# The RWKV head-pair loop, written out as straight programs on four engines

## The edit

On TensorE, ScalarE, VectorE and GpSimd the loop over pairs becomes a Python loop: the body is emitted eight times with constant indices and constant wait values. `own`, VectorE's chain of waits on its own instructions, counts on without the base that a loop needs. TensorE's `carry_wait()`, an increment of a semaphore (`carried`) that no engine waits for, is dropped from the body; it is taken out of 13 lines, each behind a wait. `ada_turn` kept its own only for a register index and so loses it in this part. SyncE's loops stay. The order of instructions on each engine is unchanged.

```diff
@@ gpsimd
-            with pool.Fori(0, KA) as j:
-                jj = bass.ds(j, 1)
+            for j in range(KA):
+                jj = slice(j, j + 1)
@@ scalar
-            with act.Fori(0, KA - 2) as j:
-                rwkv(j, True, True)
-            rwkv(KA - 2, True, False)
-            rwkv(KA - 1, False, False)
+            for j in range(KA):
+                rwkv(j, j < KA - 1, j < KA - 2)
@@ vector
-                if not isinstance(j, int) or j < KA - 1:
+                if j < KA - 1:
                     mix_pair(j, 1)
...
-            with dve.Fori(0, KA - 2) as j:
-                own.enter(j, 19)
-                rwkv(j, True, True)
-            own.leave(KA - 2)
-            rwkv(KA - 2, True, False)
-            rwkv(KA - 1, False, False)
+            for j in range(KA):
+                rwkv(j, j < KA - 1, j < KA - 2)
@@ tensor
                 pe.wait_ge(forms_decayed, j + 1)
                 pe.wait_ge(bonus_done, j + 1)
                 v_ = rkv[:, 2, :]
-                carry_wait()
...
-            with pe.Fori(0, KA - 1) as j:
-                rwkv(j, True)
-            rwkv(KA - 1, False)
+            for j in range(KA):
+                rwkv(j, j < KA - 1)
```

## The computation

```python
def step(s, inp):
    r_t, w_t, k_t, v_t, kk_t, a_t = inp
    s_kk = jnp.einsum('bhvk,bhk->bhv', s, kk_t)
    s = (s * w_t[:, :, None, :] - s_kk[..., None] * (kk_t * a_t)[:, :, None, :]
         + v_t[..., None] * k_t[:, :, None, :])
    return s, jnp.einsum('bhvk,bhk->bhv', s, r_t)
...
y_h = (y_h - mu) * lax.rsqrt(var + LNX_EPS)
bonus = jnp.sum((r_h * k_h * p['rwkv_rk']).astype(f32), axis=-1, keepdims=True) * v_h.astype(f32)
o_a = (y_a.astype(x.dtype) * g) @ p['w_proj_a']
```

## Baseline

| what | value |
|---|---|
| time, median of 3 runs | 2592.49 us (2588.3 to 2596.87) |
| the profiled execution | 2591.11 us, span 2589.3 us |
| TensorE products busy | 2395.9 us, 93% |
| VectorE busy | 1125.4 us, 43% |
| ScalarE busy | 966.6 us, 37% |
| GpSimd busy | 105.3 us, 4% |
| chain that ended last | PE 81%, DVE 6%, DMA 5%, issue 3% |
| instructions | 51891 |
| DMA queue q8, kind instruction | 124 packets, 2.03 MB |

### One profiled run, no edit

The page is one execution under the profiler, slowest core; times in us unless marked ns, Lnnn a source line. Parts: engine busy times, 40 slices in busy tenths (PEclk is TensorE's granted clock), DMA queues, the critical chain, the costliest instruction groups (busy, mean ns, idle before and its releaser), DMA issues.

```text
span 2589.3 us, 51891 instructions
## 1 busy us (share of the span) xinstructions
PE 2395.9 (93%) x19850; PEld 2088.3 (81%) x19850; DVE 1125.4 (43%) x1805; ACT 966.6 (37%) x1403; POOL 105.3 (4%) x224
## 2 busy tenths in 40 slices
PE   6799999999999999976788899979999999999997
PEld 2299977878778787644556699979999999999996
DVE  1343444353443544425233355465545455544435
ACT  1133343333333333323434233344555545433332
POOL 0000010000000000000000000000101000000000
PEclk8999999999999999967888799989999999999998
DMA  9955455655556556553688544535555555555543
GB/s 275 309 176 164 142 154 168 193 174 177 172 167 189 169 177 179 175 176 106 234 292 315 204 158 156 159 96 169 162 166 167 162 166 166 163 168 166 164 154 92
DMA packets 327428, 461.01 MB, mean 178 GB/s; under 512 B 37633, under 2 KB 208915, under 8 KB 326803
## 3 DMA queue, kind: packets, MB, share of 16 engines
q1 hardware_dynamic: 319645, 450.39, 55.1%
q10 hardware_dynamic: 7634, 8.38, 1.0%
HBM read 442.83 MB, written 15.86 MB: 177 GB/s over the span
## 4 chain that ended last, share of the span: by engine, by line
PE 81%; DVE 6%; DMA 5%; issue 3%; ACT 2%; SPq 2%; POOL 0%; DVEq 0%; ACTq 0%; POOLq 0%
PE ps L1899 76%; DMA raw<-in_w_ada 4%; PE ps L2425 3%; DVE srow L1759 0%; DVE smg L1751 0%; DVE wlo L1371 0%; ACT whi L915 0%; ACT kT L915 0%; DVE srow L1749 0%; DVE sq L1381 0%; PE ps L2444 0%; SPq L694 0%; DVE smg L1760 0%; PE ps L2341 0%; DMA prow<-in_conv_w 0%
## 5 line engine op out<-in xcount | busy, mean ns | idle before, releaser
L915 ACT ACTIVATE whi<-raw 128x1024 fp32r<-128x1024 f32 x496 | 524.7, 1058 | 886.6 <-PE ps L1899 859.6
L1899 PE MATMUL ps<-hhi,whi 128*128 128x288 f32 x2752 | 839.9, 305 | 13.9 <-DVE hlo L1415 12.6
L1899 PE MATMUL ps<-hhi,wlo 128*128 128x288 f32 x2752 | 816.4, 297 | 0.0
L1899 PE MATMUL ps<-hlo,whi 128*128 128x288 f32 x2752 | 816.1, 297 | 0.0
L1371 DVE TENSOR_TENSOR wlo<-raw,whi 128x1024 fp32r<-128x1024 f32 x384 | 469.9, 1225 | 661.8 <-ACT whi L915 661.7
L1899 PEld LDWEIGHTS ps<-hhi,whi 128*128 128x128 f32 x2752 | 522.5, 190 | 59.4 <-issue 46.5
L1899 PEld LDWEIGHTS ps<-hlo,whi 128*128 128x128 f32 x2752 | 522.4, 190 | 1.7
L1899 PEld LDWEIGHTS ps<-hhi,wlo 128*128 128x128 f32 x2752 | 521.7, 190 | 0.0
L1899 PE MATMUL ps<-fhi,wlo 128*128 128x288 f32 x704 | 207.7, 295 | 0.0
L1899 PE MATMUL ps<-fhi,whi 128*128 128x288 f32 x704 | 207.7, 295 | 0.0
L1899 PE MATMUL ps<-flo,whi 128*128 128x288 f32 x704 | 207.3, 294 | 0.0
(11 more groups left out here) (374 smaller groups left out, 2753.7 us busy)
## 6 DMA issues: line engine op xcount, KB each, us to landing
raw<-in_w_ada SPq DMA_DIRECT2D x192, 512.0 KB, 4.9
raw<-in_w_up SPq DMA_DIRECT2D x352, 256.0 KB, 2.9
raw<-in_w_in SPq DMA_DIRECT2D x160, 512.0 KB, 4.2
raw<-in_w_down SPq DMA_DIRECT2D x88, 512.0 KB, 3.9
kpage<-in_cache_k SPq DMA_DIRECT2D x64, 512.0 KB, 5.3
kpage<-in_cache_v SPq DMA_DIRECT2D x64, 512.0 KB, 4.9
raw<-in_w_out SPq DMA_DIRECT2D x32, 512.0 KB, 3.9
raw<-in_w_proj_a SPq DMA_DIRECT2D x16, 512.0 KB, 3.9
```

The costliest lines, as they stand in the source:

```text
L915: return act.activation(o, i, ACT.Copy, **k)
L1899: return pe.matmul(out, lhsT, rhs, start=start, stop=stop, **k)
```

## A guess before measuring

The prediction took TensorE to bound the loop over head pairs. Gaps of 24 us, clock 6 us and waits and increments 1 us or less made 2592 less 31, so 2561 us, between 2546 and 2576.

## Measured

Faster: a run takes 1.3% less time than it did.

The kernel took 2562.65 us (median of 4 runs, 2555.52 to 2567.3) against 2594.68 us for the kernel before (4 runs, 2588.3 to 2601.03). The ratio is 0.9874, with a 95% interval of 0.984 to 0.9909: 1.3% faster.

The account below looks back on a forecast made before the run.

Parts of the forecast that it names:

- TensorE bounds the loop: Loop over head pairs: TensorE is busy 102.44 of 107.00 us per turn, so only its idle time can come back.
- the term for the clock: Head sums after each jump back: shorter gaps raise the low granted clock, an estimated 1 us per turn, 6 us.
- The gaps are the fetch of the program: At TensorE's jump back, idle times of 2.10 and 1.93 us are program fetch at the target; six such jumps vanish.
- Four microseconds of each turn come back: Head sums start at 545.86 us, VectorE's squares are ready at 541.82: 4.0 us per turn return, 24 us in all.
- Constant waits and dropped increments: Removed semaphore increments and constant wait values lie mostly under running products: 1 us or less in all.
- Straight programs are fetched fast enough: TensorE's straight program, some 1014 products and as many loads per turn: fetch keeps pace; mid-turn stops held unlikely.
- the other outcome: Rival in eight pairs: two more 2 us fetch stops each add 32 us, ending near 2602 us; slower: 0.04.

## Review

### Why the prediction was right

**The main cause.** Each time TensorE's loop over head pairs jumped back, its program came late: about 2 us with nothing issued before the first product of the pair (1.64 to 2.23 us), and 0.7 to 2.2 us more before its sixth. The branch instruction itself took 3.6 to 4.2 us at the six taken jumps and 0.08 us where the loop was left. With the loop kept and only one instruction added, a hint that names the closing branch, the new pair began without a wait for its code: no packet of q8 came in between the start of a taken branch and the first product behind it, where the kernel before had one inside each of the six. The branch took 0.4 to 1.0 us, both gaps vanished and the kernel took 2561.51 us against 2592.04, ratio 0.9879 (0.9861 to 0.9896). The whole change has 0.9874 (0.984 to 0.9909). So the late arrival of code at the target of six taken jumps explains the gain within the uncertainty of the two ratios.

**TensorE bounds the loop, so only its idle time can come back: right about the engine.** With TensorE's program alone written out straight the kernel took 2557.18 us, with those of the other three engines alone 2596.19 us, both against 2592.04: all of the gain, and none. Not all that came back was idle time, as the term for the clock below shows.

**The gaps are the fetch of the program and not the loop's arithmetic: right.** With the hint all of the loop's arithmetic stays, on the index and on the waits (712 ALU operations on TensorE's sequencer in both traces), and both gaps, 2.10 and 1.93 us at the turn from the second to the third pair, are gone. With seven loops of one trip each, which keep the index and the branch but take no jump (their waits had become constants), the kernel took 2559.12 us. The instruction queue that follows TensorE's program moved 124 packets with the loop and 106 without jumps. The 18 packets more are three for each of the six jumps in the mean (11 came between two jumps, 8 or 9 in the same stretch with loops of one trip). One comes in inside each taken branch of 3.6 to 4.2 us, and the branch ends 1.4 to 1.5 us after it is in.

**Four microseconds of each turn come back, 24 us in six, because VectorE's squares are ready only that long before they were used: right.** From the last product of a pair to the head sums of the next, the six turns became 11.81 + 12.50 = 24.3 us shorter. The step that carried this was to look for what ends the wait next: the head sums wait 0.84 us for VectorE in the kernel after, and without that wait 6 * 0.84 = 5.0 us more would have come back.

**The clock gives 1 us per turn, 6 us in all: right in kind, too small.** The 26 products from the head sums on ran at a mean granted clock of 0.57 to 0.73 after the gaps and of 1.00 without them (at the turn of the earlier trace rows the granted clock was 0.50 from 541.8 to 548.4 us and 1.00 from 549 to 640); six such stretches fell from 32.94 to 22.67 us, 10.3 us or 1.7 per turn. The prediction had priced two products of the stretch (1.33 us against 0.65), and the low clock went on through the 24 products of the input projection behind them, until 4.7 to 7.3 us after the second gap ended.

**Constant waits and dropped increments are worth 1 us or less: right on TensorE.** The bodies between the turns, from the first transposes of a pair to its last product, did not get shorter (663.01 us before, 665.13 after, seven pairs); without the idle time that stands in them they are 659.8 and 659.0 us. On VectorE and ScalarE a little shows: from VectorE's reciprocal near the end of a pair to the squares for the next the path took 6.80 us before and 6.41 after. Of those 0.4 us, 0.20 stood between two of VectorE's operations and 0.23 ahead of `yalo`, where VectorE waits for ScalarE. Both places are ahead of the jump back, and the jump took VectorE 0.05 to 0.07 us. With TensorE alone straight, the last of the six turns, where VectorE had left its loop and took no jump, was as long as the others (3.36 us from the first product to the head sums). That makes register waits, and not the jump, the likely cost there, but no run took them apart.

**Straight programs are fetched fast enough: right.** No idle time of TensorE's products put down to "issue" stands in the first seven pairs of any kernel with TensorE straight. Nor was the loop free of fetches, as the prediction argued: q8 brought 11 packets between any two of its jumps. The queue that follows TensorE's program moved 1.74 MB against 2.03 MB; the one that follows the other engines' moved 0.26 MB against 0.20, with no loss seen. The price that the prediction put on the other outcome, 2602 us, does not follow from its terms, which give 2592 - 31 + 32 = 2593 us; no size was given for the other engines' programs, which would have to make up the 9 us more.

**What was not foreseen** is what the gain lost again: 2.12 us longer bodies, 0.39 us at the start of the first pair and 4.0 us outside the first seven pairs, in the one execution that is profiled. In the bodies TensorE's products stood idle for the conditioning weights, which come by DMA, for 3.0 us before and 6.1 after, and that is more than the 2.12 us. The other kernels fit: with the idle time of TensorE's products taken off, the seven bodies are 658.6 to 659.8 us in all six traces, and with the hint, where the weights held TensorE up for only 2.5 us, they took 661.9 us as they stand. Why the weights were waited for longer was not tested: a TensorE that catches up with its suppliers is a guess.

That the total came out at 32 us against 31 forecast is therefore in part luck: 24.3 us as forecast, a clock term of 10.3 instead of 6, and losses in place of nothing. In the spans the sum is 28.1 us; the medians, of other executions, differ by 32.0.

### What to carry to other kernels

Look at the first products behind every loop turn of the engine that bounds the stage: idle time put down to "issue" there, and missing where the same code is entered by running straight on, pointed here to code that came late, and so did a branch that took microseconds when taken (3.6 to 4.2) and next to nothing when not (0.08). Announcing the branch gave the gain back here without a longer program (ratio 0.9879 against 0.9874). The gap is worth the time up to the next wait for another engine (here 24.3 us in six turns) plus the slow clock behind it (10.3 us); the loops of the engines with slack could stay as they were, for taking them away alone gained nothing (2596.19 us against 2592.04).

### What the runs showed of the hardware

TensorE's taken jumps cost fetches that the straight program does not need. The queue q8 moved 124 packets (2.03 MB) with the loop, 106 (1.74 MB) with the program straight or in loops of one trip, and 113 with the hint. Its rows, of the kernel with the other engines straight and TensorE looping:

```profile
q8 instruction: 124, 2.03, 0.3%
q14 instruction: 32, 0.26, 0.0%
```

and of the kernel with TensorE alone straight:

```profile
q8 instruction: 106, 1.74, 0.3%
q14 instruction: 25, 0.20, 0.0%
```

So q8 follows TensorE's program and q14 mostly the others' (it read 27 with the hint, where 25 were to be expected). The difference, 124 - 106 = 18 packets over six jumps, is in the mean three packets of 2.03 MB / 124 = 16.4 KB for each jump. In the kernel before one of them comes in inside each taken branch, and at all six turns the second gap, before the sixth product, ends 1.2 to 1.4 us after the next one is in (that packet from 540.99 to 542.54 us, the product at 543.83). That the gap is the wait for that packet is a guess: it always vanished together with the first one, and no run moved it.

VectorE and ScalarE jumped back at five of the six turns, and their jumps cost no such wait: the branches took 0.05 to 0.07 us on VectorE and 0.04 to 0.05 on ScalarE, against 3.6 to 4.2 on TensorE. Nor did they cost fetches: q14 moved fewer packets with these engines looping (25) than with them straight (32), the other way round than on TensorE. In one turn of 107 us TensorE has 1014 products and as many weight loads, VectorE 85 instructions and ScalarE 66, and from 480.8 to 1039.4 us of the kernel before no packet of q14 started, while VectorE and ScalarE jumped back four times each: their bodies stayed loaded there. That they are shorter is a possible reason; no run varied their length.
